# Every other weight transfer issued by ScalarE's queue instead of SP's, ten chunks ahead

### What does this kernel compute?

```
h = RMSNorm(x); z = h @ W_in            # 2048 -> 7168
group A: differential attention, 8 heads (causal, with paged past keys and values for the samples)
group B: HGRN2 gated linear recurrence, 8 heads, state 128x128
x += concat(A, B) @ W_out               # 2048 -> 2048
g = RMSNorm(x) @ W_gate; u = RMSNorm(x) @ W_up          # 2048 -> 5632 each
x += (silu(causal conv3(g)) * u) @ W_down               # 5632 -> 2048
x += sigmoid(RMSNorm(x) @ W_pg) * (p @ W_pp)            # 2048 -> 2048, 256 -> 2048
```

### What does the change do?

The function `from_scalar(c)` names the odd chunks from 83 on (`C_FFN + AHEAD` = 82; chunk 80 begins the second gate group), 71 of the 224 chunks. SP leaves them out. ScalarE issues each of them at the very start of iteration c, ten chunks ahead, behind a wait on the same semaphore value that SP waited for. Buffers, the order of chunks, and all other work stay as they are.

```diff
 RAW_RING, SPLIT_RING = ring(RAW_FROM), ring(SPLIT_FROM)
+AHEAD = 10
+
+
+def from_scalar(c):
+
+    return c >= C_FFN + AHEAD and c % 2 == 1
...
-            weights(c)
+            if not from_scalar(c):
+                weights(c)
...
         for c in range(C_END):
+            if c + AHEAD < C_END and from_scalar(c + AHEAD):
+                x = c + AHEAD
+                act.wait_ge(lo_ready, RAW_RING[x][2] + 1)
+                act.dma_start(flat(raw(x), x), source(x)).then_inc(landed[RAW_RING[x][0]], 16)
             if not before_own(c):
                 empty(c)
```

### What does the profiler show before the change?

How to read it: one execution, slowest core, us unless ns; L and a number is a source line. 1 busy time by engine, 2 the same in 40 slices (tenths; PEclk the granted TensorE clock), 3 DMA queues, 4 the chain that set the end, 5 groups by cost and what they waited for, 6 DMA issues and landing times.

```text
span 1030.3 us, 11116 instructions; the slowest of 8 cores (1023.2 to 1030.3 us)
## 1 busy us (share of the span) xinstructions
PE 993.3 (96%) x4494; PEld 662.2 (64%) x4494; DVE 684.8 (66%) x607; ACT 610.2 (59%) x557; POOL 173.8 (17%) x141
## 2 busy tenths in 40 slices
PE   5999999999999999999999999999999998998998
PEld 4877777776776776778765566666555554554554
DVE  5747365585444673524259899998778778787877
ACT  5663563564324553324367888778777766666674
POOL 0100503000200000200110056664233420000000
PEclk9999999999999999999999999999999999998999
DMA  9637554334442334266999999999999999999993
GB/s 280 200 123 236 165 186 143 126 122 124 143 154 84 120 123 143 62 184 202 292 264 296 340 341 341 333 334 341 332 341 342 334 333 348 338 338 339 343 329 104
DMA packets 37403, 247.87 MB, mean 241 GB/s; under 512 B 5197, under 2 KB 5537, under 8 KB 8868
## 3 DMA queue, kind: packets, MB, share of 16 engines
q1 hardware_dynamic: 33784, 238.64, 69.7%
q0 software_dynamic: 3568, 8.51, 3.0%
HBM read 244.37 MB, written 2.81 MB: 240 GB/s over the span
## 4 chain that ended last, share of the span: by engine, by line
PE 64%; DMA 21%; ACT 7%; DVE 5%; issue 3%; SPq 0%; ACTq 0%; DVEq 0%
PE product L690 24%; PE product L691 9%; DMA w_raw_window<-in_w_down 9%; PE product L680 8%; PE product L676 8%; PE product L677 8%; DMA w_raw_window<-in_w_up 6%; ACT w_hi L811 4%; DVE w_lo L1103 3%; DMA w_raw_window<-in_w_gate 3%; DMA w_raw<-in_w_down 3%; PE scratch L575 2%; PE scratch L534 1%; DMA w_raw<-in_w_in 1%; PE scratch L634 1%
## 5 line engine op out<-in xcount | busy, mean ns | idle before, releaser
L1103 DVE TENSOR_TENSOR w_lo<-w_raw,w_hi 128x2048 fp32r<-128x2048 f32 (+1 forms) x99 | 227.3, 2303 | 166.2 <-ACT w_hi L811 161.7
L811 ACT ACTIVATE w_hi<-w_raw 128x2048 fp32r<-128x2048 f32 (+1 forms) x100 | 187.7, 1880 | 160.8 <-PE product L690 80.3
L1103 DVE TENSOR_TENSOR w_lo<-w_raw_window,w_hi 128x2048 fp32r<-128x2048 f32 x92 | 214.3, 2338 | 53.1 <-ACT w_hi L811 53.0
L811 ACT ACTIVATE w_hi<-w_raw_window 128x2048 fp32r<-128x2048 f32 x92 | 174.7, 1905 | 56.5 <-PE product L680 21.1
L690 PE MATMUL product<-w_hi,hT_hi 128*128 128x512 f32 x384 | 154.8, 403 | 10.9 <-ACT w_hi L811 10.9
L690 PE MATMUL product<-w_hi,hT_lo 128*128 128x512 f32 x384 | 152.7, 398 | 0.0
L676 PE MATMUL product<-w_hi,h2T_hi 128*68 128x512 f32 x352 | 139.4, 396 | 0.0
L677 PE MATMUL product<-w_hi,h2T_lo 128*68 128x512 f32 x352 | 138.5, 394 | 0.0
L680 PE MATMUL product<-w_lo,h2T_hi 128*68 128x512 f32 x352 | 97.0, 397 | 3.1 <-DVE w_lo L1103 2.8
L690 PEld LDWEIGHTS product<-w_hi,hT_hi 128*128 128x128 f32 x384 | 73.2, 191 | 33.6 <-ACT w_hi L811 11.3
L690 PE MATMUL product<-w_lo,hT_hi 128*128 128x512 f32 x384 | 93.2, 395 | 0.0
(11 more groups left out here) (236 smaller groups left out, 1357.6 us busy)
## 6 DMA issues: line engine op xcount, KB each, us to landing
w_raw<-in_w_in SPq DMA_DIRECT2D x53, 1024.0 KB, 5.3
w_raw_window<-in_w_gate SPq DMA_DIRECT2D x24, 1024.0 KB, 23.7
w_raw_window<-in_w_up SPq DMA_DIRECT2D x24, 1024.0 KB, 24.7
w_raw_window<-in_w_down SPq DMA_DIRECT2D x24, 1024.0 KB, 29.9
w_raw<-in_w_gate SPq DMA_DIRECT2D x12, 1024.0 KB, 21.6
w_raw<-in_w_up SPq DMA_DIRECT2D x12, 1024.0 KB, 23.3
w_raw<-in_w_down SPq DMA_DIRECT2D x12, 1024.0 KB, 29.8
w_raw_window<-in_w_out SPq DMA_DIRECT2D x10, 1024.0 KB, 8.7
```

The lines of the kernel that those rows point to most:

```text
L811: return nc.scalar.activation(out, in_, f, **kw)
L1103: dve.tensor_tensor(flat(lo, c), flat(raw(c), c), flat(hi, c).bitcast(F32), ALU.subtract).then_inc(lo_ready, 1)
```

### What were the times without the change?

| | |
|---|---|
| median of 3 runs | 1029.0 us (1028.47 to 1031.46) |
| the profiled execution | 1032.06 us |
| its span on the slowest core, core 6 | 1030.3 us |
| spans of the 8 cores | 1023.2 to 1030.3 us |
| granted TensorE clock, mean of each core | 0.992 to 0.996 |
| busy: PE, VectorE, ScalarE, POOL | 993.3, 684.8, 610.2, 173.8 us |
| DMA traffic of core 6 | 247.87 MB, mean 241 GB/s |

### What happened to the run time?

The changed kernel is slower: 1033.07 us against 1028.62 us for the kernel before, medians of six runs each. That is +4.0 us, where +3.4 was forecast.

What follows compares the result with a forecast made beforehand. The prediction took full DMA engines, then a PE-set rest, to bound the kernel. Landing order 3.1 us plus one issue on the chain 0.3 us gave +3.4 us, median 1029.0 to 1032.4 us, range 1024.5 to 1039.

Steps and rivals of the forecast that it cites:

- What bounds the kernel: DMA engines full from 578 to 976 us; the end set by PE's progress by 934 us plus a PE-set rest.
- The later issue costs nothing: Odd chunks issued 5 to 8 us later from chunk 83 on; over three chunks stay in flight, cost nothing.
- ScalarE's issues: 71 issues on ScalarE at 0.33 us each, 23 us in all, fitting its waits except one on the chain.
- The 0.3 us for one issue on the chain: Chunk 219's issue in iteration 209, ahead of a `high` PE waits for, adds 0.3 us.
- The third rival: ScalarE becomes the bound if an issue exceeds 1.6 us; 36 us more at 2.5 us; 0.12 including queues hindering each other.
- Two queues in turn, half the rate each: DMA engines serve SP's and ScalarE's queues in turn, so each brings one chunk per 6.2 us.
- The order of landing, 3.1 us: Odd chunks overtake SP's backlog; even ones land 3.7 us late and PE waits from 740 us; net cost 3.1 us.
- 6 to 13 us after issue: Sign: odd transfers land this soon after issue, even ones 28 us or more from 740 us on.
- With both queues never empty the lag stays.: The even chunks' lag of 3.7 us persists; up to 700 us the stock of landed chunks hides it.
- Nothing gives this back: PE's waits for even chunks 3.7 us late are not recovered, because after 934 us PE is the bound.
- the order costs nothing: Rival: service by age or slack swallows the lag, leaving only 0.3 us, 1029.3 us; chance 0.28.
- two queues bring more: Rival: from 577.6 to 1017.5 us, 4.4 us gained per 1% of DMA rate, up to 13 us; chance 0.18.

Runs made afterwards that it cites:

- 141 issues: Against the changed kernel, ScalarE issues every chunk from 83 on, so one queue carries the stream; 1.0007 of the kernel before.
- the kernel that begins at `w_down`: Against the changed kernel, ScalarE issues only the odd chunks from 161 on; 1.0058 of the kernel before.
- the square on the third chip: Changed kernel at ten or eleven ahead, two queues to the end: 1.0044, 1.0031 of the kernel before; SP alone from chunk 204: 1.0015, 1.0016.
- eight ahead: Against the changed kernel, ScalarE issues the odd chunks from 83 on eight chunks ahead in place of ten; 1.0067 of the kernel before.
- eleven ahead: Against the changed kernel, odd chunks from 83 issued eleven ahead, not ten; 1.0030 of the kernel before, 1.0016 on another chip with SP alone from 204.

### Why was the prediction right in size, and where it failed?

- **What bounds the kernel.** Right. The DMA engines, full from 578 to 976 us, and then a rest that PE sets. With every edit the rate from 740 to 976 us stayed at 336 to 341 GB/s on core 0. The border lies later than forecast, though: not at 934 us but at the copy of chunk 212, with 38 to 40 us behind it.
- **The later issue costs nothing.** Right, and shown alone: 1.0001. In the changed kernel the share is 0.99 or 1.00 on every core from 578 to 740 us.
- **ScalarE's issues.** Right: 334 ns forecast at 330, and most start inside a copy (845.20 us in one that runs from 845.02), so they take nothing from it. The 0.3 us for one issue on the chain can't be told from none: 141 issues cost 1.0007 (0.9996 to 1.0017). The third rival is refuted by that.
- **Two queues in turn, half the rate each.** Right: chunk 161 took 12.3 us past older chunks of which one took 40.5. That each queue lands a chunk per 6.2 us follows from the alternation alone.
- **The order of landing, 3.1 us. This step failed.** The forecast had the odd chunks overtake SP's backlog, so that "the even chunks are 3.7 us late, and the odd ones come as much too early". The runs show the opposite: odd chunks late in their turn by 2.5 to 3.6 us against even spacing (5.60 and 6.64 us in place of 3.1), and ScalarE idles 1.92 us before an odd copy and 0.19 us before an even one. I had left out two things: the first transfer on the empty queue took 11.4 us, 3.9 of them before its first packet, and the odd chunks' later issue (forecast at 5 to 7 us; measured against the even chunks, 4.7 us for chunk 83 and 1.4 to 6.6 for those behind it) eats the lead that a queue of their own gives. I had worked out that delay, and used it only for the question of the stock. The working also had a slip: of chunk 81 its own figures leave 2.3 us on SP's queue, not 2.7, which is worth 0.8 us of the lag. Landing "6 to 13 us after issue" held only at the start (10.1 to 11.4 us for chunk 83); in `w_down` it is 25 us, beside 28.6 us for the even chunks. The forecast's mechanism exists, as the kernel that begins at `w_down` shows (1.0058), but it is not this change's.
- **"With both queues never empty the lag stays."** Right, from chunk 84 to the end. **"Nothing gives this back."** Wrong in general: SP alone in the last stage gives 3.0 us back on the third chip, by the ratios, and there that is most of the change's loss.
- **The size.** +3.4 forecast, +4.0 (2.7 to 5.3) measured. The agreement is luck: 3.1 of the 3.4 us were for chunks that are not late. By the square on the third chip the change's 0.44% is 0.29% from the last stage on two queues and 0.15% from before it; the forecast had all of it in a lag of even chunks.
- **The rivals.** That the order costs nothing is refuted by 1.0039 and 1.0044 beside 1.0001 and 1.0007 for one queue. That two queues bring more is refuted by the rate: 338 and 340 GB/s.

By the Trainium skill (DMA: Bandwidth & Descriptors, section "Issuing engines are not separate DMA queues") a second issuing engine saves only the time of issuing. The unchanged rate agrees. The order of landing does change, at up to 0.67% of the time here.

**What stays open.** Two-queue kernels on the third chip have ratios 0.15% above 1 even with SP in the last stage (eleven ahead: 1.0016, 1.0002 to 1.0030, with landings at 3.53 / 2.71 us early and 4.56 / 1.60 late), while on another chip ten ahead with SP at the end lost nothing (1.0000, 0.9987 to 1.0013). Whether those 1.6 us are chance, the uneven cores, or a cost of two queues as such, no run tells apart. Open too is the estimate that a chunk is late by half of the time since the landing ahead of it: it comes near the loss at every distance, but no run holds both queues at an even lag on all cores. Nor can the 0.13% between ten and eleven ahead be told from nothing.

### What carries over to other kernels?

Where one stream keeps the DMA engines full and is consumed just in time, a second queue moves no more bytes and takes away the order of landing, which one queue gives for nothing. Before moving half of a stream, work out the entry: what stands on the old queue, how long the first transfer on the new one takes, and how much later the new engine reaches its issue, since that lag stays for as long as both queues are busy. If a stream is split all the same, look at where its consumer last waits for a landing: handing the last 20 of 224 chunks back to one queue was worth 0.15 to 0.29% here.

### What was not expected of the hardware?

- A 1 MB transfer on an empty queue beside a queue with three or four such transfers took 11.4 us to land, almost four times the 3.1 us of a chunk at the full rate and 5 us more than at half of it; its first packet started only 3.9 us after the issue.
- After that each queue landed a chunk per 6.2 us, and the lag between the queues did not wear off in 400 us: 5.60 / 0.78 us at its start, 6.64 / -0.51 at its end; eight ahead 13.49 / -6.76 and 13.24 / -7.09.
- An issue on ScalarE takes 334 ns, the same as SP's 328, and it ran while a copy of 1.92 us was at work.
